# Order of work around output projection, cross attention and the last norm of a two-block transformer kernel

**Profiler page.** The page is one execution under the profiler, slowest core; times in us unless marked ns, Lnnn a source line. Parts: engine busy times, 40 slices in busy tenths (PEclk is TensorE's granted clock), DMA queues, the critical chain, the costliest instruction groups (busy, mean ns, idle before and its releaser), DMA issues.

```text
span 1826.3 us, 22533 instructions
## 1 busy us (share of the span) xinstructions
PE 1786.6 (98%) x9265; PEld 1513.9 (83%) x9265; DVE 1289.4 (71%) x1293; ACT 1032.3 (57%) x1067; POOL 107.6 (6%) x107
## 2 busy tenths in 40 slices
PE   8998999999999999999999999999999999999998
PEld 7987888887888787788899888888888899888886
DVE  6876799999999998655478655555554777755554
ACT  5554688889898886544344454435443544444442
POOL 1010211101010100000000000000000100000000
PEclk9999999999999999999999999999999999999999
DMA  9842789999999999555464355546554754446550
GB/s 349 257 153 104 296 344 404 413 390 414 406 409 413 409 412 367 196 184 188 147 253 159 138 179 187 193 168 218 186 185 161 275 186 158 167 161 220 184 191 38
DMA packets 69916, 450.26 MB, mean 247 GB/s; under 512 B 11299, under 2 KB 11671, under 8 KB 18608
## 3 DMA queue, kind: packets, MB, share of 16 engines
q1 hardware_dynamic: 59744, 425.44, 61.9%
q0 software_dynamic: 9856, 22.78, 4.0%
q10 hardware_dynamic: 208, 0.54, 0.1%
HBM read 448.50 MB, written 14.16 MB: 253 GB/s over the span
## 4 chain that ended last, share of the span: by engine, by line
PE 82%; DMA 7%; DVE 6%; ACT 3%; issue 2%; POOL 0%; ACTq 0%; POOLq 0%; SPq 0%; DVEq 0%
PE PS L492 22%; PE PS L494 22%; PE PS L493 22%; PE PS L1644 8%; DMA ring<-in_wt 6%; PE PS L1650 2%; DVE wl L470 2%; DVE morel L470 1%; PE PS L2263 1%; ACT wh L461 1%; PE PS L1635 1%; PE PS L2789 1%; PE PS L531 1%; ACT yr L1994 1%; ACT us L1971 0%
## 5 line engine op out<-in xcount | busy, mean ns | idle before, releaser
L470 DVE TENSOR_TENSOR wl<-ring,wh 128x2048 fp32r<-128x2048 f32 (+1 forms) x345 | 782.1, 2279 | 290.7 <-ACT wh L461 290.0
L461 ACT ACTIVATE wh<-ring 128x2048 fp32r<-128x2048 f32 (+1 forms) x345 | 657.2, 1908 | 299.9 <-PE PS L494 269.4
L492 PE MATMUL PS<-wh,XTh 128*128 128x512 f32 x952 | 378.7, 398 | 7.6 <-DVE XTl L595 2.9
L494 PE MATMUL PS<-wh,XTl 128*128 128x512 f32 x952 | 371.9, 391 | 0.0
L493 PE MATMUL PS<-wl,XTh 128*128 128x512 f32 x952 | 371.6, 390 | 0.0
L492 PEld LDWEIGHTS PS<-wh,XTh 128*128 128x128 f32 x952 | 179.1, 188 | 45.5 <-DVE wl L470 4.0
L494 PEld LDWEIGHTS PS<-wh,XTl 128*128 128x128 f32 x952 | 179.1, 188 | 38.3
L493 PEld LDWEIGHTS PS<-wl,XTh 128*128 128x128 f32 x952 | 179.4, 188 | 35.3 <-issue 0.2
L1644 PE MATMUL PS<-wh,xgT 128*128 128x512 f32 x384 | 154.9, 403 | 0.0
L1644 PE MATMUL PS<-wl,xgT 128*128 128x512 f32 x384 | 150.8, 393 | 0.0
L492 PE MATMUL PS<-wh,hTh 128*128 128x512 f32 x352 | 137.6, 391 | 0.0
(11 more groups left out here) (443 smaller groups left out, 2556.2 us busy)
## 6 DMA issues: line engine op xcount, KB each, us to landing
ring<-in_wt SPq DMA_DIRECT2D x389, 1024.0 KB, 6.8
park<-in_wt SPq DMA_DIRECT2D x9, 1024.0 KB, 6.9
xtmp<-in_norm_g POOLq DMA_DIRECT2D x6, 512.0 KB, 5.1
ring<-in_wt SPq DMA_DIRECT2D x4, 512.0 KB, 7.6
toep<-frow POOLq DMA_DIRECT2D x1, 2048.0 KB, 55.0
y_d<-in_zero POOLq DMA_DIRECT2D x1, 2048.0 KB, 38.5
yy<-y_d POOLq DMA_DIRECT2D x4, 512.0 KB, 5.8
bv<-in_b_b_in POOLq DMA_DIRECT2D x1, 1536.0 KB, 9.0
```

The costliest lines, as they stand in the source:

```text
L461: s.activation(k.pieces(i)[0], k.raw(i), ACT.Copy).then_inc(*k.w_hi.up(i))
L470: v.tensor_tensor(l, k.raw(i), h.bitcast(F32), ALU.subtract).then_inc(*k.w_lo.up(i))
L492: pe.matmul(o, lhsT=left[0], rhs=right[0], start=first, stop=False)
L494: return pe.matmul(o, lhsT=left[1], rhs=right[0], start=False, stop=final)
```

**Timings so far.**

| what | us |
|---|---|
| median of 3 runs | 1832.05 (1828.74 to 1832.53) |
| the profiled execution, own time | 1828.17 |
| its span in the profile | 1826.3 |
| PE busy | 1786.6 (98%) |
| DVE busy | 1289.4 (71%) |
| ACT busy | 1032.3 (57%) |
| POOL busy | 107.6 (6%) |

**Computes.**

```python
def rms_norm(x, g):
    xf = x.astype(jnp.float32)
    y = xf * lax.rsqrt(jnp.mean(xf * xf, axis=-1, keepdims=True) + EPS)
    return (y * g.astype(jnp.float32)).astype(x.dtype)
...
def memory_cross_attention(xn, memn, w_cq, w_ckv, w_co):
    bsz, s, _ = xn.shape
    q = (xn @ w_cq).reshape(bsz, s, X_HEADS, X_HEAD_DIM)
    kv = (memn @ w_ckv).reshape(bsz, memn.shape[1], 2, X_HEADS, X_HEAD_DIM)
    k, v = kv[:, :, 0], kv[:, :, 1]
    sc = jnp.einsum('bshd,bmhd->bhsm', q, k).astype(jnp.float32) * (1.0 / math.sqrt(X_HEAD_DIM))
    p = jax.nn.softmax(sc, axis=-1)
    o = jnp.einsum('bhsm,bmhd->bshd', p.astype(v.dtype), v).reshape(bsz, s, X_HEADS * X_HEAD_DIM)
    return o @ w_co
...
def second_block(...):
    h = x
    for i in range(DEPTH_2):
        ...
        h = h + 0.5 * swiglu(rmsnorm(h, norm_g[i, 2]), ffn_w_in[i, 1], ffn_w_out[i, 1])
    return rmsnorm(h, final_g)
```

**Modification.** In the output projection, the turning of the mLSTM output (`ht`) is put ahead of the product of part 1 with tile 1, and the split of the part that follows part 0 (it is part 3 of `out`) ahead of the copies of the turned output. The low halves of tile 1 in the entry of cross attention stand on both sides of a split. The split behind the first part of `cq` moves on VectorE from between the turned queries and the maxima to a place behind the shares of tile 1. In the last norm, tile 0's mean, scaling and store are made between the sums of tiles 0 and 1; tile 1's squares are taken in halves, and its scaling and store are shared out in halves, one by VectorE and the queue of SyncE, one by ScalarE and its own queue.

```diff
--- before.py
+++ after.py
@@ -210,7 +210,7 @@
 
 STAGES = ("first", "memory", "cross", "moe", "f0", "A", "f1", "f2", "B", "f3", "end")
 LANDINGS = ("ident", "cst", "rows", "x0", "x1", "rel", "ones", "mem", "b", "toep", "sel", "gmix", "gmem", "ga", "gl", "gc", "late", "gf", "gn", "gcn", "wr", "xn", "zero", "yy", "bt", "ki",
-            "wsp", "bsp", "bcol", "bv", "gain", "out", "w0", "half0", "half1", "park0", "park1", "park2", "park3", "park4", "park5", "w1", "w2", "w3", "w4", "xg0", "xg1", "yd0", "yd1",
+            "wsp", "bsp", "bcol", "bv", "gain", "out", "out2", "w0", "half0", "half1", "park0", "park1", "park2", "park3", "park4", "park5", "w1", "w2", "w3", "w4", "xg0", "xg1", "yd0", "yd1",
             "rest_xg", "rest_w", "rest_yd")
 A0 = 32296
 
@@ -675,6 +675,9 @@
             enter_gain(v, k, nxt, t, nn, m.v.at(f"x{t}.{nn}"))
         if nxt is k.end:
             split_lo(v, k, k.after[i - 2 + t])
+            if t == 0:
+                enter_mean(v, k, nxt, 0)
+                end_rows(v, k, 0, 0, 1024, "out0")
             continue
         if t:
             enter_mean(v, k, nxt, 0)
@@ -685,6 +688,13 @@
     if nxt is not k.end:
         split_lo(v, k, k.after[i])
         enter_mean(v, k, nxt, 1)
+
+
+def end_rows(v, k, t, c0, c1, name):
+
+    v.wait_ge(*k.end.g.at(f"rs{t}"))
+    v.tensor_scalar(k.xg_[:, t, c0:c1], k.xg_[:, t, c0:c1], k.rstd[:, t:t + 1], None, ALU.mult).then_inc(
+        *k.end.v.up(name))
 
 
 def tail_scalar(s, k, m, i, h, nxt):
@@ -943,12 +953,13 @@
         out(0, t, 0, 0)
     for t in T:
         pe.wait_ge(*m.v.at(f"kc{t}"))
-        out(1, t, 1, 0)
+    out(1, 0, 1, 0)
     for t in T:
         pe.wait_ge(*m.v.at(f"hn{t}"))
         for j in range(4):
             mm = pe.transpose(bank(2 + t, 128, 128 * j), k.hm[:, t, 128 * j:128 * j + 128], k.ident)
         mm.then_inc(*m.pe.up(f"ht{t}"))
+    out(1, 1, 1, 0)
     pe.wait_ge(*m.v.at("hl0"))
     out(2, 0, 0, 4)
     out(3, 0, 1, 4)
@@ -1254,13 +1265,13 @@
         v.wait_ge(*columns_done(k, m, i + 15, "kc", b))
         v.tensor_tensor(k.kcT[:, b, :], bank(KEY_BANKS[b], 256), k.rbm, ALU.mult).then_inc(*m.v.up(f"kc{b}"))
     split_lo(v, k, k.after[i + 15])
+    split_lo(v, k, k.after[k.at["out"]])
     for t in T:
         h, l = [x[:, 4:8, 128 * t:128 * t + 128] for x in XT]
         v.wait_ge(*m.s.at(f"hh{t}"))
         v.tensor_tensor(l, bank(2 + t).rearrange("p (k i) -> p k i", k=4), h.bitcast(F32), ALU.subtract).then_inc(
             *m.v.up(f"hl{t}"))
     i = k.at["out"]
-    split_lo(v, k, k.after[i])
     split_lo(v, k, k.after[i + 1])
 
     def into_cross(t, nn, done):
@@ -1275,8 +1286,9 @@
     split_lo(v, k, k.after[i + 2])
     into_cross(1, 1, k.w_used.at(i + 3))
     enter_mean(v, k, c, 0)
+    enter_low(v, k, c, 1, CROSS_BANKS, halves=(0,))
     split_lo(v, k, k.after[i + 3])
-    enter_low(v, k, c, 1, CROSS_BANKS)
+    enter_low(v, k, c, 1, CROSS_BANKS, halves=(1,))
     enter_mean(v, k, c, 1)
     i = k.at["cq"]
     v.wait_ge(*c.g.at("rs1"))
@@ -1329,6 +1340,7 @@
     v.wait_ge(*k.d["wr"].at("wre"))
     v.memset(k.wrg_flat[:, 288:384], 0.0)
     v.tensor_tensor(k.wrg, k.wr, wide(k.col("ffn", 0, 8), 8, 36), ALU.mult).then_inc(*k.moe.v.up("wrg"))
+    split_lo(v, k, k.after[i])
     split_lo(v, k, k.after[i + 1])
     low(1)
     i = k.at["co"]
@@ -1451,12 +1463,12 @@
                               accum_out=k.sq[:, 4 * t + h:4 * t + h + 1])
         sq.then_inc(*m.s.up(f"hq{t}"))
     split_hi(s, k, k.after[i + 15])
+    split_hi(s, k, k.after[k.at["out"]])
     for t in T:
         s.wait_ge(*m.pe.at(f"ht{t}"))
         s.activation(XT[0][:, 4:8, 128 * t:128 * t + 128], bank(2 + t).rearrange("p (k i) -> p k i", k=4),
                      ACT.Copy).then_inc(*m.s.up(f"hh{t}"))
     i = k.at["out"]
-    split_hi(s, k, k.after[i])
     split_hi(s, k, k.after[i + 1])
     enter_scalar(s, k, c, 0, CROSS_BANKS, c.v.at("x0.1"), k.xsc)
     split_hi(s, k, k.after[i + 2])
@@ -3046,12 +3058,13 @@
     b_vector(v, k, k.f3)
     ffn_vector(v, k, k.f3, k.at["f3"], 4, k.end)
     m = k.end
-    for t in T:
-        enter_mean(v, k, m, t)
-    for t in T:
-        v.wait_ge(*m.g.at(f"rs{t}"))
-        v.tensor_scalar(k.xg_[:, t, :], k.xg_[:, t, :], k.rstd[:, t:t + 1], None, ALU.mult).then_inc(
-            *m.v.up(f"out{t}"))
+    v.wait_ge(*m.s.at("sq1.0"))
+    v.tensor_scalar(k.rstd[:, 1:2], k.ss[:, 1:2], 1.0 / 1024, 1e-6, ALU.mult, ALU.add).then_inc(*m.v.up("ms1.0"))
+    v.wait_ge(*m.v.at("ms1.0"))
+    v.wait_ge(*m.s.at("sq1"))
+    v.scalar_tensor_tensor(k.rstd[:, 1:2], k.ss2[:, 1:2], 1.0 / 1024, k.rstd[:, 1:2], ALU.mult, ALU.add).then_inc(
+        *m.v.up("ms1"))
+    end_rows(v, k, 1, 0, 512, "out1")
 
 
 def scalar_program(s, k):
@@ -3069,9 +3082,19 @@
     b_scalar(s, k, k.f3)
     ffn_scalar(s, k, k.f3, k.at["f3"], 4, k.end, k.f3.g.at("rs1"))
     m = k.end
-    for t in T:
-        s.wait_ge(*k.f3.v.at(f"x{t}.1"))
-        s.activation(k.junke[:, t, :], k.X[:, t, :], ACT.Square, accum_out=k.ss[:, t:t + 1]).then_inc(*m.s.up(f"sq{t}"))
+    s.wait_ge(*k.f3.v.at("x0.1"))
+    s.activation(k.junke[:, 0, :], k.X[:, 0, :], ACT.Square, accum_out=k.ss[:, 0:1]).then_inc(*m.s.up("sq0"))
+    for nn, total in enumerate((k.ss, k.ss2)):
+        o = slice(512 * nn, 512 * nn + 512)
+        s.wait_ge(*k.f3.v.at(f"x1.{nn}"))
+        s.activation(k.junke[:, 1, o], k.X[:, 1, o], ACT.Square, accum_out=total[:, 1:2]).then_inc(
+            *m.s.up(("sq1.0", "sq1")[nn]))
+    s.wait_ge(*m.g.at("rs1"))
+    s.wait_ge(*m.v.at("xg1.1"))
+    s.activation(k.xg_[:, 1, 512:1024], k.xg_[:, 1, 512:1024], ACT.Copy, scale=k.rstd[:, 1:2]).then_inc(
+        *m.s.up("out1"))
+    s.wait_ge(*m.s.at("out1"))
+    s.dma_start(k.out[0, 128:256, 512:1024], k.xg_[:, 1, 512:1024]).then_inc(*k.d["out2"].up(0))
 
 
 def gpsimd_program(g, k):
@@ -3108,9 +3131,11 @@
             sp.wait_ge(*k.d["yy"].at(3))
         load_part(sp, k, i)
     for t in T:
+        c1 = (1024, 512)[t]
         sp.wait_ge(*k.end.v.at(f"out{t}"))
-        sp.dma_start(k.out[0, 128 * t:128 * t + 128, :], k.xg_[:, t, :]).then_inc(*k.d["out"].up(t))
+        sp.dma_start(k.out[0, 128 * t:128 * t + 128, 0:c1], k.xg_[:, t, 0:c1]).then_inc(*k.d["out"].up(t))
     sp.wait_ge(*k.d["out"].at(1))
+    sp.wait_ge(*k.d["out2"].at(0))
 
 
 def build(nc, a, out, counts):
```

**Effect.** Run time stayed within half a per cent, down by 0.31%.

The changed kernel took 1824.22 us (median of 6 runs, 1821.57 to 1827.81). The kernel before, now with 6 runs, took 1829.09 us (1828.23 to 1832.53). The ratio is 0.9969 with a 95% interval of 0.9959 to 0.998, so the change saves 4.9 us by the medians and between 3.7 and 7.5 us by the interval (0.2% and 0.41% of 1829).

What follows compares the result with a forecast made beforehand. The prediction took TensorE to bound most of the span, and the full weight stream (411 GB/s) between about 300 and 690 us. Savings of 2.9 + 1.5 = 4.4 us gave 1827.6 us, range 1825.0 to 1831.0 us.

Steps and rivals of the forecast that it cites:

- so 1827.6 us: Whole kernel: 2.9 us ahead of the experts plus 1.5 us at the end, 4.4 us saved, giving 1827.6 us.
- That is 2.9 us: From 140 to 185 us: TensorE's waits of 0.98, 0.90 and 0.69 us vanish, plus 0.3 us of a fourth.
- Only some 0.3 us: Cross attention: of TensorE's 1.41 us wait for turned queries some 0.3 us goes, two maxima still standing ahead of the copy.
- It counts only if the stream starts as much earlier: Weight stream, full from 400 to 600 us: the 2.9 us counts if it starts earlier; two loads wait for cross attention's probabilities.
- 1.5 us in all: Last 10 us: scaling 0.8 us sooner and 1.3 us less transfer, some of it already hidden, save 1.5 us.
- The part credited to the earlier scaling: Last norm: with half the squares, one root and half a scaling per engine left, scaling comes 0.8 us sooner.
- The part credited to fewer bytes: Final store: 0.5 MB instead of 1 MB behind the last sum, 1.3 us less transfer, some already hidden.
- The slower way: Weight stream: later split frees its ring slot about 12 us later, a 2.6 us load is lost; 1834 us, slower chance 0.05.

**Why the prediction was right in its direction and wrong in its number.**

The main cause of the measured outcome is that TensorE no longer waits three times ahead of the expert stage. With that part of the change alone the kernel took 1826.12 us against 1829.38 us, ratio 0.998 (0.997 to 0.999), and the stretch from the scaled memory keys to the sum of cross attention's output fell from 55.39 to 51.92 us. With the new end alone it took 1828.12 us, ratio 0.9993 (0.9984 to 1.0003).

- **The number itself, 1827.6 us within 1825.0 to 1831.0: missed.** The failed step is the base of the sum: "so 1827.6 us" takes 4.4 us from 1832.05 us, the median of three runs that lay 1828.74 to 1832.53. Six runs of the same kernel have a median of 1829.09 us, 23 others one of 1829.38 us. From 1829.09 us the sum gives 1824.7 us, beside 1824.22 measured. So 3.0 of the 3.4 us by which the forecast missed are the base, and the lower bound of 1825.0 us missed by 0.8 us. Three runs that spread over 3.8 us leave a base uncertain by nearly as much as the 4.4 us that were forecast, and my range was laid around the highest part of them.
- **"That is 2.9 us" ahead of the experts: mechanism right, size too small.** Three waits of 0.98, 0.90 and 0.69 us were to vanish and did, but they were worth 3.4 us, not 2.6. The term was read from the idle times of the matmuls; those of the weight loads at the same places, 1.22, 1.32 and 0.94 us, make 3.48 us. With the output projection's order alone put back 2.37 us of it were lost; the low half ahead of a split is the other 1.05 us.
- **"Only some 0.3 us" for the wait for turned queries: wrong, it is nothing.** The wait went from 1.41 to 1.34 us. With only the split between the turned queries and the maxima put back, the stretch from the scaled memory keys to the sum of cross attention took 51.94 us instead of 51.97. VectorE waits 2.95 us for the scores there, and the 2.29 us split fits into that.
- **"It counts only if the stream starts as much earlier": right.** With the change ahead of the experts alone, the first weight loads that wait for the probabilities of cross attention were issued at 180.56 us instead of 183.95 us, and the median time fell by 3.3 us. From the sum of cross attention to tile 1's last sums single executions took 1623.4 to 1628.7 us, a scatter that would hide a lost lead of 3.4 us. But it goes with the places at which TensorE's clock fell: of two executions with drops at the same places, the one without the lead (the new end alone) took 1628.46 us and the one with it (the changed kernel with one split put back) 1627.99 us. A lost lead would have made the second 3.4 us longer than the first.
- **"1.5 us in all" at the end: wrong, it is 0.6 us.** The part credited to the earlier scaling, 0.8 us, was right in kind: the last scaling ends 0.64 us sooner behind the sums. Of these, 0.61 us are the halved squares and what follows them up to the start of the scaling, and only 0.03 us the sharing of it between two engines, as ScalarE takes 0.72 us for half of what VectorE did in 0.75 us. The part credited to fewer bytes, 0.7 us, does not exist: with 1 MB, 0.5 MB or 0.13 MB behind the scalings the span ended 5.2 to 5.3 us after the last scaling. I had read the transfer at 400 GB/s as the link that holds the end, since it was the last thing to be seen.
- **The slower way, the late split freeing its ring slot too late: did not happen.** With the split early or late the lead at the sum of cross attention was the same. The load of 2.6 us that was to be lost is not seen behind it: from that sum to the first sum behind the experts' outputs it took 524.6 to 527.0 us (mean 525.7) in the five kernels with the late split, and 525.7 to 526.9 us (mean 526.3) in the three with the early one. The clock fell for longer in those three (0.91 against 0.96 from 190 to 230 us), so a cost of under about 1 us could hide here.

The wrong sizes cancel in part, by luck: +0.8 us for the three waits, -0.3 us for the fourth and -0.9 us at the end turn the 4.4 us of the forecast into the 4.0 us (3.42 + 0.58) that the traces account for, of the 4.9 us between the medians. The rest is within the scatter of runs: the interval of the ratio reaches from 3.7 to 7.5 us.

**What to carry to other kernels.**

Read a single wait of TensorE from the idle time of its weight loads, not of its matmuls: here 3.48 us against 2.57 us, with 3.42 us gained. Before sharing an instruction between two engines, look at what the slower one takes for its half: here 0.72 us against 0.75 us for the whole. Before moving work away from in front of an instruction, look whether what that instruction needs is there: an engine that would wait 2.95 us carries a 2.29 us split for nothing. When a forecast gain is 0.2%, put the range around the spread of the runs and not around the median of three, and compare profiled executions stretch by stretch between landmarks, since their totals here differed by 6.6 us where the change was worth about 4 to 5. Where such stretches differ in unchanged code, compare executions whose granted clock fell at the same places.

**What the runs showed of the hardware.**

TensorE's granted clock fell at places where the engine had just been idle (busy 2.43 us of 4 in the kernel before, then a clock of 0.70), but not at each of them (busy 2.68 and 3.08 us of 4 in the changed kernel, then 1.00), and whether it fell differed from one execution to the next with the same code. The stretch before the first block's norm took 17.40 to 17.46 us in the four executions in which it fell there, and 15.87 to 15.88 us in the four in which it did not. Two kernels that differ only in the queue of the last store took 1623.37 and 1628.67 us from cross attention to the last sums, the second with drops at three more places. Six runs of the changed kernel, sorted by their mean clock, took 1821.57 us at 0.997, 1823.40 at 0.996, 1823.15 at 0.995, 1825.04 and 1825.47 at 0.994 and 1827.81 at 0.993.

The span ends a nearly fixed 5.2 to 5.3 us after the last scaling, whether 1 MB, 0.5 MB or 0.13 MB is stored behind it, by one queue or by two. A store of 256 KB landed 2.0 us after its issue on SyncE's queue and 2.5 us on ScalarE's when both ran together, one of 64 KB 1.6 us after it on either. The Trainium skill, "DMA: Bandwidth & Descriptors", Anatomy of one DMA, gives about 2.0 us of fixed cost for each DMA from GpSimd and bytes at 436 GB/s on top; by that the estimate would be 2.6 us for 256 KB and 2.2 us for 64 KB. The stores here, from SyncE and ScalarE, landed sooner than that (2.0, 2.5 and 1.6 us), and their cost is likewise mostly not bytes: four times the bytes added 0.4 us on SyncE's queue and 0.9 us on ScalarE's.
